# A hybrid encoder step on one core: another order of the first chunk's work on four queues

## The edit

All of it is in chunk 0. TensorE: the projection of c_u comes ahead of the sample's transposes. ScalarE: `cu_out` comes ahead of `sample_hi`, the high halves 16 to 21 come ahead of many of W_out's pieces, and pieces 14 and 15 come behind the second pair's probabilities. VectorE: the low halves and scales come ahead of the taps of the long convolution, of which now 11 instead of 6 stand behind the probabilities, and `w_scale(10)` stands ahead of pair 0's `probs_lo`. Sync queue: pair 0's probabilities are sent behind the load of piece 11, not behind that of piece 15.

```diff
 (sync queue)
-            for p in range(RAW, PIECES):
-                keep(p - RAW)
-                load_piece(p)
             def first_sync(x_here, y_here, x_next, x_after):
+                for p in range(RAW, PIECES - RAW):
+                    keep(p - RAW)
+                    load_piece(p)
                 probs_leave(0, 0, N)
+                for p in range(PIECES - RAW, PIECES):
+                    keep(p - RAW)
+                    load_piece(p)
                 for p in range(PIECES - RAW, PIECES):
                     keep(p)
                 probs_arrive(0, 0, N)
 (TensorE)
-                sample_transposes()
                 memory_product(5)
                 project(0, N, "c_u")
+                sample_transposes()
                 memory_product(6)
 (ScalarE)
                 w_high(11)
+                cu_out(0, N)
                 sample_hi()
                 w_square(18)
-                cu_out(0, N)
                 w_high(12)
...
                 w_high(15)
-                for k in range(2, 5):
-                    piece_hi(k)
                 w_high(16)
+                piece_hi(2)
+                piece_hi(3)
+                w_high(17)
+                w_square(20)
+                exps(0, N, 0)
+                piece_hi(4)
+                w_square(21)
                 piece_hi(5)
-                exps(0, N, 0)
-                for k in range(6, 8):
-                    piece_hi(k)
-                w_high(17)
+                w_high(18)
+                piece_hi(6)
+                w_high(19)
+                d_high(0, N)
+                piece_hi(7)
+                probs_hi(0, N, 0)
                 piece_hi(8)
-                w_high(18)
-                piece_hi(9)
-                w_square(20)
-                piece_hi(10)
-                w_square(21)
-                piece_hi(11)
-                d_high(0, N)
-                probs_hi(0, N, 0)
-                piece_hi(12)
-                w_high(19)
-                for k in range(13, 15):
-                    piece_hi(k)
                 act.wait_ge(wsq_ok.sem, FT)
                 scaled_out(0, N, "a_g", gate[:, 2, :, 0:N], ACT.Silu, ag_ok)
+                piece_hi(9)
+                exps(0, N, 1)
+                piece_hi(10)
+                raw_keep(0)
+                w_high(20)
+                piece_hi(11)
+                w_high(21)
+                piece_hi(12)
+                piece_hi(13)
+                probs_hi(0, N, 1)
+                piece_hi(14)
                 piece_hi(15)
-                raw_keep(0)
-                exps(0, N, 1)
-                for k in range(20, 22):
-                    w_high(k)
-                probs_hi(0, N, 1)
                 b_gate(0, N)
 (VectorE, the list behind values_lo(0), as it is after)
                 w_low(15)
                 taps(0, N, 17, 18)
                 w_scale(9)
                 va_out(0, N)
                 softmax_max(0, N, 0)
                 w_low(16)
                 conv_a_taps(0, N)
                 w_low(17)
                 softmax_rcp(0, N, 0)
                 pool_diff(0, N)
                 ab_out(0, N)
                 w_low(18)
                 w_scale(10)
                 probs_lo(0, N, 0)
                 softmax_max(0, N, 1)
                 w_low(19)
                 d_low(0, N)
                 ya_out(0, N)
                 w_low(20)
                 taps(0, N, 18, 19)
                 softmax_rcp(0, N, 1)
                 w_low(21)
                 taps(0, N, 19, 20)
                 probs_lo(0, N, 1)
                 taps(0, N, 20, 31)
```

More of the change, by code:

```diff
@@ L1819, in first_chunk @@
                 taps(0, N, 10, 11)
+                for k in range(9, 11):
+                    w_low(k)
+                w_scale(6)
                 pool_weights_lo()
                 taps(0, N, 11, 13)
-                for k in range(9, 11):
-                    w_low(k)
+                w_low(11)
                 taps(0, N, 13, 14)
-                w_scale(6)
+                sample_lo()
                 taps(0, N, 14, 15)
-                w_low(11)
-                sample_lo()
-                taps(0, N, 15, 16)
@@ L1830, in first_chunk @@
                 w_scale(7)
                 w_low(12)
[L1832 to L1836, removed]
+                taps(0, N, 15, 16)
+                w_scale(8)
+                w_low(13)
+                taps(0, N, 16, 17)
                 keys_lo(0)
-                w_scale(8)
                 value_scale(0)
-                taps(0, N, 20, 21)
+                w_low(14)
@@ L1841, in first_chunk @@
                 values_lo(0)
+                w_low(15)
+                taps(0, N, 17, 18)
+                w_scale(9)
                 va_out(0, N)
                 softmax_max(0, N, 0)
-                w_low(15)
-                taps(0, N, 21, 22)
+                w_low(16)
+                conv_a_taps(0, N)
+                w_low(17)
+                softmax_rcp(0, N, 0)
                 pool_diff(0, N)
-                w_low(16)
-                w_scale(9)
-                softmax_rcp(0, N, 0)
@@ L1850, in first_chunk @@
-                conv_a_taps(0, N)
-                taps(0, N, 22, 23)
-                w_low(17)
                 ab_out(0, N)
+                w_low(18)
+                w_scale(10)
                 probs_lo(0, N, 0)
                 softmax_max(0, N, 1)
-                w_low(18)
-                taps(0, N, 23, 24)
                 w_low(19)
-                taps(0, N, 24, 25)
+                d_low(0, N)
                 ya_out(0, N)
-                d_low(0, N)
-                w_scale(10)
+                w_low(20)
@@ L1863, in first_chunk @@
+                taps(0, N, 18, 19)
                 softmax_rcp(0, N, 1)
-                for k in range(20, 22):
-                    w_low(k)
+                w_low(21)
+                taps(0, N, 19, 20)
                 probs_lo(0, N, 1)
-                taps(0, N, 25, 31)
+                taps(0, N, 20, 31)
                 yx_out(0, N)
```

## What the kernel has to compute

```python
h = _rmsnorm(x, norm_g)
u = jnp.einsum('btd,de->bte', h, w_in)
a_b, a_c, a_x, a_g, b_v, b_a, b_g, c_u, c_g, x_q, x_g = jnp.split(u, N_SPLITS, axis=-1)
v = a_c * a_x
y_a = a_b * _dwconv(vpad, conv_a_w) * jax.nn.silu(a_g)
glu = b_v * jax.nn.sigmoid(b_a)
z = _layernorm(_dwconv(gpad, conv_b_w) + conv_b_bias, ln_b_g, ln_b_b)   # 31 taps
y_b = jax.nn.silu(z) * jax.nn.silu(b_g)
d = pooled - c_u                                   # trailing means of c_u
y_c = (einsum(d, pool_w) + pool_bias) * pool_scale * jax.nn.silu(c_g)
p = jax.nn.softmax(q @ mem_k.T * HD ** -0.5)       # 4 heads, 256 memory rows
y_x = (p @ mem_v) * jax.nn.silu(x_g)
out = _rmsnorm(x + concat(y_a, y_b, y_c, y_x) @ w_out, final_norm_g)
```

## Where the time went without the edit

| | before |
|---|---|
| median of 3 runs | 1472.85 us (1472.01 to 1474.01) |
| the profiled execution's own time | 1474.04 us |
| its span | 1472.2 us |
| TensorE matmul busy | 1430.6 us (97%) |
| VectorE busy | 1180.9 us (80%) |
| ScalarE busy | 561.3 us (38%) |
| GpSimd busy | 216.5 us (15%) |
| mean granted TensorE clock | 0.996 |

### One profiled run, no edit

One profiled execution on the slowest core, in us unless ns is written; L12 is line 12 of the kernel. 1 busy time (PEld: TensorE's weight loads), 2 busy tenths in 40 slices (PEclk: granted clock), 3 DMA queues, 4 the chain that ended last, 5 costly groups with the idle time before them and its releaser, 6 DMA issues.

```text
span 1472.2 us, 32643 instructions
## 1 busy us (share of the span) xinstructions
PE 1430.6 (97%) x11766; PEld 1224.2 (83%) x11766; DVE 1180.9 (80%) x3087; ACT 561.3 (38%) x1237; POOL 216.5 (15%) x180
## 2 busy tenths in 40 slices
PE   5898999999999999999999999999999999999997
PEld 4687888888888888888888888888888888888875
DVE  6896696987959697895959789695968869596897
ACT  7775243333324333332434233243423423242342
POOL 0062011111101111110111111011111111111111
PEclk9999999999999999999999999999999999999999
DMA  9976455555364556446355654635565463545663
GB/s 265 259 268 211 170 174 188 200 199 199 114 239 146 185 199 227 172 128 252 118 197 188 228 185 139 251 107 203 182 215 187 160 247 91 216 168 199 231 206 118
DMA packets 127522, 280.88 MB, mean 191 GB/s; under 512 B 12297, under 2 KB 69309, under 8 KB 127485
## 3 DMA queue, kind: packets, MB, share of 16 engines
q1 hardware_dynamic: 127485, 280.40, 55.3%
HBM read 221.86 MB, written 58.49 MB: 190 GB/s over the span
## 4 chain that ended last, share of the span: by engine, by line
PE 87%; DVE 6%; DMA 2%; issue 2%; ACT 2%; SPq 2%; POOL 0%; ACTq 0%; DVEq 0%
PE u L621 20%; PE u L622 19%; PE u L623 19%; PE sps L621 5%; PE sps L623 4%; PE sps L622 4%; PE qps L621 4%; PE qps L623 4%; PE qps L622 4%; PE ops L730 2%; DVE z L1603 1%; DMA ring<-wo_split 1%; DMA w_hl<-in_w_in 1%; DVE w_hl L1584 1%; SPq L397 1%
## 5 line engine op out<-in xcount | busy, mean ns | idle before, releaser
L621 PE MATMUL u<-h_hi,w_hl 128*128 128x256 f16 x2816 | 770.1, 273 | 2.8 <-DVE w_hl L1584 2.7
L622 PE MATMUL u<-h_lo,w_hl 128*128 128x256 f16 x2816 | 769.1, 273 | 0.0
L623 PE MATMUL u<-h_hi,w_hl 128*128 128x256 f16 x2816 | 769.0, 273 | 0.0
L1603 DVE SCALAR_TENSOR_TENSOR z<-glu,cst,z 128x256 f32<-128x256 f32 x960 | 412.3, 499 | 0.5
L621 PEld LDWEIGHTS u<-h_hi,w_hl 128*128 128x128 f16 x2816 | 276.4, 98 | 47.4 <-issue 7.9
L623 PEld LDWEIGHTS u<-h_hi,w_hl 128*128 128x128 f16 x2816 | 276.1, 98 | 32.5
L622 PEld LDWEIGHTS u<-h_lo,w_hl 128*128 128x128 f16 x2816 | 276.2, 98 | 32.2 <-issue 0.7
L1050 ACT ACTIVATE gate<-u,inv 128x256 f32<-128x256 f32 x192 | 79.5, 466 | 113.8 <-PE u L623 113.5
L2107 POOL TENSOR_TENSOR sa<-cu 128x540 f32<-128x540 f32 x16 | 30.0, 1877 | 548.6 <-ACT cu L1050 477.9
L621 PE MATMUL sps<-ring,y_hi 128*128 128x512 f32 x256 | 101.8, 398 | 2.3 <-POOL y_lo L2092 2.1
L621 PE MATMUL qps<-ring,y_hi 128*128 128x512 f32 x256 | 101.8, 398 | 0.5 <-DMA ring<-wo_split 0.5
(11 more groups left out here) (317 smaller groups left out, 1978.5 us busy)
## 6 DMA issues: line engine op xcount, KB each, us to landing
ring<-wo_split SPq DMA_DIRECT2D x248, 512.0 KB, 7.8
ob<-in_x_prompt SPq DMA_DIRECT2D x34, 512.0 KB, 4.2
probs_turned<-probs SPq DMA_DIRECT2D x128, 128.0 KB, 2.4
pt<-probs_turned SPq DMA_DIRECT2D x32, 512.0 KB, 3.6
out<-ob SPq DMA_DIRECT2D x32, 512.0 KB, 3.1
rows_turned<-rows SPq DMA_DIRECT2D x112, 128.0 KB, 2.4
w_hl<-in_w_in SPq DMA_DIRECT2D x20, 512.0 KB, 7.3
wo_split<-ring SPq DMA_DIRECT2D x16, 512.0 KB, 5.0
```

Source lines behind the costliest of these rows:

```text
L621: nc.tensor.matmul(out, a_hi, b_hi, start=first, stop=False)
L622: nc.tensor.matmul(out, a_hi, b_lo, start=False, stop=False)
L623: return nc.tensor.matmul(out, a_lo, b_hi, start=False, stop=last)
L1603: ins = nc.vector.scalar_tensor_tensor(z[:, c, 0:n], glu[:, c, k:k + n], w, z[:, c, 0:n], ALU.mult, ALU.add)
```

## Forecast, written ahead of the run

It took about 54 to 128 us of chunk 0 as bound by TensorE and VectorE in turn. At most about 12 us were to be had, but a later mix makes it 3.5 to 4 us slower: 1476.5 us, range 1467 to 1482.

## On the chip

Change in run time: +0.67%.

The changed kernel is slower: 1483.1 us (median of 4 runs, 1480.8 to 1483.87) against 1472.66 us before (4 runs), a ratio of 1.0067 with a 95% interval of 1.005 to 1.0085. The profiled execution is the fastest of the four, with a span of 1479.0 us against 1472.2; the spans of the other three were 1481.2 to 1482.1 us. The profiled execution before was the slowest of its four (1474.04 us). The two traces thus show 6.8 us of a loss of about 10.

What follows compares the result with a forecast made beforehand.

Steps and rivals of the forecast that it cites:

- TensorE 4 to 6 us ahead up to b_g: Chunk 0, up to b_g: TensorE runs some 4 to 6 us ahead under the new order.
- The lead is lost at attend(0), by one chain: Chunk 0: group 10's scale at 104 us, probabilities turned by 108, second exponentials about 112; TensorE's lead lost at attend(0).
- The last piece at 125 us and the probabilities at 129: Chunk 0: W_out's last piece split at about 125 us, 9 us later; pair 0's probabilities land at about 129.
- The shift stays: 3.5 to 4 us slower: Chunk 0: mix starts at about 130 us instead of 126.4, order behind it unchanged, so 3.5 to 4 us slower.

## Looking back

### Why the prediction was right in direction and wrong in size

The forecast was 1476.5 us, in a range of 1467 to 1482; the kernel took 1483.1 us. Its chain of waits was right, and the step that failed is the length of one stretch of that chain.

**The main cause.** TensorE waits 17.9 us for pair 0's turned probabilities, where it waited 1.3 us, and starts attend(0), the first product with them, at 133.8 us instead of 123.5. The probabilities go through DRAM, and their read-back stands behind the stores of all pieces of W_out. The last piece is now split at 128.7 us instead of 116.5, because ScalarE's new list puts pieces 10 to 15 behind the second exponentials. Those exponentials wait until the first pair's turned probabilities are stored, and VectorE turns them only behind a scale that TensorE gives after b_g. The new lists of ScalarE and the sync queue alone, put into the kernel before, made it take 1.0049 of its time; taken out of the whole change they brought it from 1.0067 to 1.0018.

**TensorE 4 to 6 us ahead up to b_g.** Right: the sums for group 10, which TensorE takes behind the projection of b_g, came at 104.7 us instead of 109.9, a lead of 5.2 us, and at attend(0) it was 6.3 us. With c_u ahead of the transposes and nothing else changed, the kernel took 0.998 of the time before, a gain of about 3 us.

**The lead is lost at attend(0), by one chain.** Right in its links. Forecast and trace: the scale of group 10 at 104 us, 105.1; the turning done by 108, 108.5; the second exponentials at 112, which is when their table load began (112.5), the first of them at 113.8. Moving the scale of group 10 behind the products with the gate of y_a started the turning 5.4 us earlier and brought the whole change to 1.0021; reading the probabilities back right behind the store of piece 13 started attend(0) 5.8 us earlier and brought it to 1.0029.

**The last piece at 125 us and the probabilities at 129.** This is the step that failed, in its size. They came at 128.7 and 133.7 us. The chain's start was nearly right (112.5 us for 112), but from there to the last piece it took 16.2 us and not 13. The forecast has no term for VectorE and GpSimd slowing each other in this list. They met there; their timelines after (start, length) show it:

```profile
119.09 2.90 DVE L1606 SCALAR_TENSOR_TENSOR z<-glu,cst,z 128x256 f32<-128x256 f32 x2
121.91 1.22 DVE L1622 TENSOR_SCALAR st<-st 128x4 f32<-128x4 f32 x1
...
124.48 0.88 DVE L1606 SCALAR_TENSOR_TENSOR z<-glu,cst,z 128x256 f32<-128x256 f32 x2
```

```profile
118.40 4.71 POOL L2096 TENSOR_TENSOR ring<-rows,ring 128x512 fp32r<-128x512 f32 x3 [0.77 <-ACT ring L1118]
```

The two instructions of a tap took 2.90 us beside a run of three of GpSimd's pieces and 0.88 us right behind it, and the small scaling of the sums took 1.22 us where it took 0.16 in the kernel before. That is 3.1 us (2.90 - 0.88 + 1.22 - 0.16), and it stands ahead of the second probabilities and so of pieces 14 and 15. With ScalarE's and the sync queue's lists put back, GpSimd had no piece left at this point, and the same items of VectorE's list were short:

```profile
120.94 0.87 DVE L1602 SCALAR_TENSOR_TENSOR z<-glu,cst,z 128x256 f32<-128x256 f32 x2
121.73 0.16 DVE L1618 TENSOR_SCALAR st<-st 128x4 f32<-128x4 f32 x1
```

The Trainium skill ("SBUF — State Buffer", section "SBUF: two separate sides") says that VectorE and GpSimd share a pair of ports, which one of them holds for a whole instruction while the other is blocked; among VectorE's instructions this concerns those with two SBUF inputs, against a GpSimd instruction that reads SBUF. The taps and the pieces are such instructions, and the 2.90 us against 0.88 agree. The landing added another 1 us: from the end of the last piece's split to the landing 5.0 us passed, 4.61 of them in the read-back itself, where the forecast had 4 for the whole. The forecast also took 115.2 us for the last piece in the kernel before; that is where its split began, and it ended at 116.5. The piece was expected 9 us later than before and came 12.2 us later.

**The shift stays: 3.5 to 4 us slower.** The mix, which follows attend(0) on TensorE, was to start at 130 us instead of 126.4. It started at 135.3 us, 8.9 us later than before, and this is the step above carried on. Most of the shift stayed: 7.8 us at the chunk's last low half (163.41 us against 155.60) and 6.8 us in the span. TensorE's clock was 0.50 in every window from 120 to 132 us, in which it did nothing; that is 1.2 GHz instead of 2.4, and the 12 products of attend(0) took 1.49 us instead of 0.90. Before, too, TensorE had idled ahead of the mix, and its clock had fallen behind that (window of the kernel before; the third number from the right is the clock):

```profile
128.00:132.00 4.00, 4.00 (x27) 3.06 (x26) 4.00 (x7) 2.28 (x6) 2.85 (x2) 0.66 0.59 140
```

**A part that the prediction passed over.** The stall of VectorE for the scale of group 10 was named as a link of the chain, but not as a cost of its own. With the lists of ScalarE and the sync queue put back, the change still took 1.0018 of the time before, and 0.9984 once that scale stood behind the products with the gate of y_a: 0.34% for one item placed where VectorE had to wait 4.8 us for it. The trace shows 1.7 us of these 5 at the chunk's last low half.

**What stays open.** The timed loss is about 10 us and the two profiled executions show 6.8. The one before was 1.4 us above its median and the one after 2.3 us below, which is the difference; where executions of one kernel differ was not seen. In the nine traces, of both kernels and of the seven between, 1315.6 to 1317.2 us passed from the start of chunk 0's last low half to the end of the span, so these nine differ by under 2 us behind that point. ScalarE's list and the sync queue's were changed together in every run, so that ScalarE's is the one that delays the pieces is read from the chain of waits and not shown by a run of its own. That the meeting of VectorE and GpSimd cost 3.1 us is a sum of rows; no run took away this meeting alone.

### What to carry to other kernels

Before an item is moved ahead in an engine's list, look at what it waits for: a wait ahead of its time holds everything behind it, here VectorE for 5.7 us. Without that wait ScalarE's second exponentials began 4.3 us earlier (their table load at 108.2 us instead of 112.5). Follow a transfer back through its queue, since a read-back that needs nothing of the last pieces can still stand behind their stores, and every delay of those pieces is then its own. When several lists change at once, time each part alone and the whole without it: here the c_u part was a gain of 0.2%, ScalarE's and the sync queue's lists cost 0.49%, and VectorE's list cost 0.38% (1.0018 with it and the c_u part, 0.998 with the c_u part alone), nearly all of it through the one scale.

### What the runs showed of the hardware

One elementwise subtraction of 128x512 on GpSimd takes 1.3 us alone. When it falls beside a row of VectorE's taps, either side may pay. With the read-back moved ahead of the last two stores, the subtraction for y_a took 6.16 us beside the 22 instructions of the postponed taps, and the row took 8.76 us, 0.4 us for each (start and length; the first line is VectorE's row):

```profile
129.09 8.76 DVE L1608 SCALAR_TENSOR_TENSOR z<-glu,cst,z 128x256 f32<-128x256 f32 x22
132.81 6.16 POOL L2093 TENSOR_TENSOR y_lo<-ya,y_hi 128x512 fp32r<-128x512 f32 x1 [5.22 <-ACT y_hi L1183]
```

The row ended at 137.85 us and the subtraction at 138.97, 1.1 us later. With the scale of group 10 moved behind the products with y_a's gate as well, it took 6.05 us, and again it ended 1.1 us behind the row. With ScalarE's and the sync queue's lists put back, the same subtraction took 1.29 us beside the same 22 instructions, and VectorE paid, with a row of 10.79 us:

```profile
126.91 10.79 DVE L1602 SCALAR_TENSOR_TENSOR z<-glu,cst,z 128x256 f32<-128x256 f32 x22
129.58 1.29 POOL L2087 TENSOR_TENSOR y_lo<-ya,y_hi 128x512 fp32r<-128x512 f32 x1 [18.27 <-ACT y_hi L1178]
```

Later in that row GpSimd's next subtraction, for y_c, took 3.04 us and also ended 1.1 us behind it. What decides which side pays is not shown by these runs. The pair of ports that "SBUF — State Buffer" in the Trainium skill describes ("SBUF: two separate sides": whichever starts first holds it for its instruction) fits a delay of one instruction. The 4.9 us that the subtraction lost beside instructions of 0.4 us is far more than one, and there the measurement decides. Such a wait can eat part of an earlier start of the mix: TensorE waited 2.2 us for the subtraction of 6.16 us, and of the 5.8 us gained at attend(0) 1.5 were left at the chunk's last low half.
